# A hybrid decoder layer on one core: modulation units in two batches a gate round, the split counted in projection units, an opening in another order and a later token store

## The diff under test

There are four parts.

1. M_ORDER goes. The eight modulation units of a gate round run in two batches of four: units 0 to 3 between projection units 3 and 4, units 4 to 7 behind unit 7, directly before `turn_mods`. SyncE issues batch 0 ahead of slab 4 and batch 1 behind slab 7.
2. ScalarE and VectorE count the lead in projection units: at unit n they split unit n + 2, on ScalarE ahead of the sigmoid of unit n. The second and third products of gate and branch go to a tile `mt` of their own. Round 0's extra work hangs on units 0 to 5.
3. The opening is reordered: tile 0 runs before the parameter rows, its turn in the middle of tile 1; the later turns come two units into the next tile, tiles alternate between two banks (`ADA_BANK`: Y and BA). The bias table is made after tile 1, in two banks and three strips of 32 partitions instead of six banks, and is copied by two instructions after ScalarE's squares and tile 1. Slabs 0 to 3 of the projections are loaded behind units 1, 3, 5 and 7 of the last tile. Unit 1's split comes later, between the last slices of h.
4. The token store `d_x` waits for the split of projection unit 8 and not for tile 6.

```diff
 def gate_slabs (SyncE)
+            for n in range(4):
+                slab(Unit(U_M, 8, it, n), w_in, 8 * (n % 2), it * P + (COL_G + n // 2 * D))
...
+            for n in range(AG):
+                ada_load(slots[:, n], it + HEAD, n, b_in[n], a_used, it * 8 + (8 * HEAD - AG + 1 + n))
+            for n in (4, 5):
+                slab(Unit(U_M, 8, it, n), w_in, 8 * (n % 2), it * P + (COL_G + n // 2 * D))
...
+            slab(Unit(U_M, 8, it, 7), w_conv_br, 0, it * P, k=4)
+            for n in range(AG):
+                ada_load(slots[:, n], it + HEAD, n + AG, b_in[n], a_used, it * 8 + (8 * HEAD + 1 + n))
 SyncE, opening
-                if n == HEAD - 1 and l in (3, 7):
-                    u = l // 4
-                    slab(Unit(U_QKV, 4, 0, u), w_in, 8 * u, 0)
-        for l in (2, 3):
-            slab(Unit(U_QKV, 4, 0, l), w_in, 8 * (l % 2), P)
+                if n == HEAD - 1 and l % 2:
+                    u = l // 2
+                    slab(Unit(U_QKV, 4, 0, u), w_in, 8 * (u % 2), u // 2 * P, free=True)
 GpSimd
-        gp.wait_ge(b_out, 6)
-        gp.dma_start(d_bias, brows).then_inc(bias_st, 16)
+        gp.wait_ge(b_out, 2)
+        for g in range(G):
+            gp.dma_start(d_bias[:, g, :], brows[32 * g:32 * g + HG, :]).then_inc(bias_st, 16)
         gp.wait_ge(x_out, 17)
-        gp.wait_ge(a_used, 8 * (HEAD - 1))
+        gp.wait_ge(w_lo, Unit(U_QKV, 4, 0, 8).lo_done)
         gp.dma_start(d_x, xT.rearrange("p k t -> p (k t)")).then_inc(xT_st, 16)
 def gates (ScalarE)
-            for l in range(16):
-                kind, n = M_ORDER[(l + 2) % 16]
-                if kind == 0:
...
-                    hi(Unit(U_M, 8, it, n + 8 * ((l + 2) // 16)))
+            for n in range(8):
+                if n == 4:
+                    act.wait_ge(w_attn, it * 16 + 16)
+                lead(U_M, 8, it, n)
+                if n in (1, 3, 5):
                     act.wait_ge(w_used, Unit(U_M, 8, it, n).used)
...
+            act.wait_ge(a_used, it * 8 + (8 * HEAD + 8))
+            act.wait_ge(mod_tr, it + (HEAD + 1))
+            nc.scalar.copy(mod_rows, BA).then_inc(mod_row, 1)
 def gates (VectorE)
-            for l in range(14):
-                leads(l)
+            for l in range(6):
+                lead(U_M, 8, it, l)
...
-                        leads(14)
-                        leads(15)
+                        lead(U_M, 8, it, 6)
...
-                    o = half(dst, hf) if n == 0 else half(sg[:, i, :], hf)
+                    o = half(dst, hf) if n == 0 else half(mt[:, n - 1, :], hf)
...
-                    step.settle()
-                    dve.tensor_tensor(dst, dst, sg[:, i, :], ALU.add).then_inc(br_out, 1)
+                    dve.tensor_tensor(dst, dst, mt[:, n - 1, :], ALU.add).then_inc(br_out, 1)
...
+            lead(U_M, 8, it, 7)
             mod_columns(dve, it + HEAD, it + (HEAD + 1))
...
+        gates(0, {0: [sample_probs, lambda: pool(0)], 1: [lambda: pool(1)], 2: [probs_columns, lambda: pool(2)],
+                  3: [lambda: sample_outputs(0), lambda: sample_outputs(2), lambda: pool(3)],
+                  4: [lambda: sample_outputs(4), lambda: sample_outputs(6), sample_columns, lambda: group(0), lambda: group(1)],
+                  5: [lambda: group(2), lambda: group(3), branch_lo]})
 TensorE
+        def ada_batch(slots, it, part):
+            if part == 0:
+                pe.wait_ge(mod_row, it + (HEAD + 1))
+            for n in range(AG):
+                pe.wait_ge(b_in[n], it * 32 + 16 * (part + 1))
+                for k in range(2):
+                    kk = 2 * (AG * part + n) + k
+                    strip = 32 * (kk % 4)
+                    m = pe.matmul(BA[strip:strip + 32, :], cF[:, kk, :], slots[:, n, k, :],
+                                  start=(kk < 4), stop=(kk >= 12), skip_group_check=True)
+                m.then_inc(a_used, 1)
...
+        pe.wait_ge(c_split, 2)
+        head_units(0, 0, 8)
         pe.wait_ge(row_in, 16 * 7)
...
+        head_units(1, 0, 4)
+        turn_mods(0)
+        head_units(1, 4, 8)
+        pe.wait_ge(bias_in, 32)
+        for n0, n1, bank in ((0, 385, X[:, 1, :]), (385, BW, Y[:, 1, :])):
+            for g in range(G):
+                m = pe.matmul(bank[32 * g:32 * g + 32, 0:n1 - n0], relb[:, g, :], onehot[:, g, n0:n1], start=True, stop=True)
...
+            if n == 3:
+                pe.wait_ge(b_out, 2)
...
+        head_units(2, 0, 2)
+        turn_mods(1)
         pe.wait_ge(diag_done, 1)
...
+        head_units(2, 2, 8)
+        for n in range(3, HEAD):
+            head_units(n, 0, 2)
+            turn_mods(n - 1)
+            head_units(n, 2, 8)
+        turn_mods(HEAD - 1)
 def gates (TensorE)
+            chunk(U_M, 8, it, 0, X, x_free, it * 3 + C_M)
             behind(1)
+            chunk(U_M, 8, it, 2, Y, y_free, it * 3 + C_M, between=lambda: behind(2))
+            behind(3)
+            ada_batch(slots, it, 0)
+            chunk(U_M, 8, it, 4, X, x_free, it * 3 + (C_M + 1), between=lambda: behind(4))
+            behind(5)
...
             branch(u, Y, y_free, it * 3 + (C_M + 2), 0, 6, 4).then_inc(w_used, 1)
+            ada_batch(slots, it, 1)
             turn_mods(it + HEAD)
...
+        gates(0, a0raw, {1: lambda: pe.wait_ge(ptail_out, 2), 2: probs_columns,
+                         3: lambda: (sample_values(0), sample_values(2)),
+                         4: lambda: (sample_values(4), sample_values(6), last_gathers(), group(0)),
+                         5: lambda: (group(1), group(2), group(3))})
```

More of the change, by code:

```diff
@@ L84, in constants @@
     for row in range(P):
-        if row % 32 < 27:
+        if row % 32 < 9:
             sel[row, row % 32 % 9] = 1
@@ L347, in sync_program @@
                     slab(Unit(U_PC, 16, it, 2 * c + l), w_in, 8 * l, it * 256 + col)
[L348 to L363, removed]
@@ L572, in head_tile @@
             act.wait_ge(mod_tr, n + 1)
-            nc.scalar.copy(mod_rows, BA).then_inc(mod_row, 1)
+            nc.scalar.copy(mod_rows, ADA_BANK[n % 2]).then_inc(mod_row, 1)
         def squares(blocks):
@@ L593, in scalar_program @@
         head_tile(1)
+        act.wait_ge(b_mm, 1)
+        nc.scalar.copy(brows[:, 0:385], X[0:32 * G, 1, 0:385]).then_inc(b_out, 1)
+        nc.scalar.copy(brows[:, 385:BW], Y[0:32 * G, 1, 0:BW - 385]).then_inc(b_out, 1)
         act.wait_ge(rb_mm, 1)
@@ L602, in scalar_program @@
             if q == 3:
-                for l in range(2):
-                    hi(Unit(U_QKV, 4, 0, l), first=True)
+                hi(Unit(U_QKV, 4, 0, 0), first=True)
             act.wait_ge(h_pre, 5 * q + 1)
@@ L609, in scalar_program @@
                 k = 4 * q + i
+                if k == KD - 2:
+                    hi(Unit(U_QKV, 4, 0, 1), first=True)
                 act.wait_ge(h_pre, 5 * q + i + 2)
@@ L808, in norm_root @@
         act.activation(dst[:, HALF:T], X[:, 1, 0:HALF], ACT.Sqrt, bias=eps, scale=1.0 / D).then_inc(done, 1)
-    BIAS_MM = [(g, n0, n1) for g in range(G) for n0, n1 in ((0, 385), (385, BW))]
-    BIAS_BANK = [BS, BO, X[:, 0, :], X[:, 1, :], Y[:, 0, :], Y[:, 1, :]]
+    ADA_BANK = [Y[:, 0, :], BA]
     X_BANK = [X[:, 0, :], BS, BO, X[:, 1, :]]
@@ L873, in vector_program @@
             if q == 3:
-                for l in range(2):
-                    lo(Unit(U_QKV, 4, 0, l))
+                lo(Unit(U_QKV, 4, 0, 0))
             dve.wait_ge(mod_out, 2 * q + 3)
@@ L889, in vector_program @@
                 k = 4 * q + i
+                if k == KD - 1:
+                    lo(Unit(U_QKV, 4, 0, 1))
                 if i < 4:
@@ L1412, in chunk, with head_units @@
                     between()
-        def ada_full(slots, landed, count, n, j):
-            if j == 0:
-                pe.wait_ge(mod_row, n + 1)
-            pe.wait_ge(landed, count)
-            for k in range(2):
-                kk = 2 * j + k
-                m = pe.matmul(BA[32 * (kk % 4):32 * (kk % 4) + 32, :], cF[:, kk, :], slots[:, k, :],
-                              start=(kk < 4), stop=(kk >= 12), skip_group_check=True)
-            m.then_inc(a_used, 1)
+        def ada_batch(slots, it, part):
[9 more added lines that the diff above has]
+                m.then_inc(a_used, 1)
+        def head_units(n, j0, j1):
+            if j0 == 0 and n >= 2:
+                pe.wait_ge(mod_row, n)
+            for j in range(j0, j1):
+                pe.wait_ge(a_in[j], 16 * (n + 1))
+                for k in range(2):
+                    kk = 2 * j + k
+                    strip = 32 * (kk % 4)
+                    m = pe.matmul(ADA_BANK[n % 2][strip:strip + 32, :], cF[:, kk, :], araw[:, j, k, :],
+                                  start=(kk < 4), stop=(kk >= 12), skip_group_check=True)
+                m.then_inc(a_used, 1)
         def turn_mods(n):
@@ L1431, in turn_mods @@
             m.then_inc(mod_tr, 1)
-        def head_tile(n):
-            for l in range(8):
-                ada_full(araw[:, l], a_in[l], 16 * (n + 1), n, l)
-            turn_mods(n)
```

(7 more changed lines are left out.)

114 lines of the change are left out of this document (35 added, 79 removed).

## The computation

```python
mod = (jax.nn.silu(c) @ w_ada + b_ada).reshape(nb, N_MOD, 1, D_MODEL)   # 9 rows x 12288, 6 groups of 2048
h = rms_norm(x, norm_g[0]) * (1 + mod[:, 1]) + mod[:, 0]
q, k, v, p, gb, gc, hc, gl = jnp.split(h @ w_in, SPLITS, axis=-1)
...
gates = jax.nn.sigmoid(gl.reshape(nb, t, N_BRANCH, D_MODEL))
merged = gates[:, :, 0] * br_a + gates[:, :, 1] * br_b + gates[:, :, 2] * br_c
x = x + mod[:, 2] * rms_norm(merged @ w_o, norm_g[1])
```

## Baseline

| | |
|---|---|
| median of 3 executions | 3398.83 us (3395.74 to 3401.34) |
| the profiled execution | 3399.94 us, span in the profile 3398.4 us |
| mean granted clock of TensorE in it | 0.968 of 2.4 GHz |
| busy: TensorE, VectorE, ScalarE, GpSimd | 3181.3, 1303.3, 866.7, 101.6 us |
| opening, to the first projection product | 0 to 152.1 us |
| gate rounds 1 to 15 | 762.5 to 1565.5 us |

### One profiled run, no edit

The page is one execution under the profiler, slowest core; times in us unless marked ns, Lnnn a source line. Parts: engine busy times, 40 slices in busy tenths (PEclk is TensorE's granted clock), DMA queues, the critical chain, the costliest instruction groups (busy, mean ns, idle before and its releaser), DMA issues.

```text
span 3398.4 us, 61430 instructions
## 1 busy us (share of the span) xinstructions
PE 3181.3 (94%) x25171; PEld 3004.7 (88%) x25171; DVE 1303.3 (38%) x2101; ACT 866.7 (26%) x1286; POOL 101.6 (3%) x188
## 2 busy tenths in 40 slices
PE   6699999979999999998989999999999999999998
PEld 2399988868888888888988999999999999999997
DVE  2222344542222222224356444344443444434445
ACT  2122222211211112113234322323223222232323
POOL 1000001000000000000000000000000000000000
PEclk9899999989999999999998999999999999999999
DMA  8843323335454535445323232232332323223233
GB/s 290 315 128 101 107 58 114 97 109 159 130 169 131 165 118 164 139 143 168 89 70 99 89 98 89 84 98 85 94 94 84 98 85 94 89 88 93 89 94 126
DMA packets 520980, 402.18 MB, mean 118 GB/s; under 512 B 15158, under 2 KB 461818, under 8 KB 519956
## 3 DMA queue, kind: packets, MB, share of 16 engines
q1 hardware_dynamic: 509298, 356.77, 34.3%
q0 software_dynamic: 11504, 42.65, 3.5%
HBM read 383.66 MB, written 20.24 MB: 119 GB/s over the span
## 4 chain that ended last, share of the span: by engine, by line
PE 73%; DVE 3%; ACT 1%; issue 1%; DMA 0%; ACTq 0%; DVEq 0%
PE X L1386 10%; PE X L1387 10%; PE X L1388 10%; PE Y L1386 9%; PE Y L1387 9%; PE Y L1388 9%; PE BA L1421 1%; PE BA L1386 1%; PE BT L1388 1%; PE BO L1388 1%; PE BA L1388 1%; PE BA L1387 1%; PE BT L1387 1%; PE BS L1386 1%; PE BT L1386 1%; PE BS L1388 1%
## 5 line engine op out<-in xcount | busy, mean ns | idle before, releaser
L1386 PE MATMUL X<-hH,whi 128*128 128x260 f32 x3232 | 943.0, 292 | 56.6 <-DVE wlo L821 30.9
L1387 PE MATMUL X<-hL,whi 128*128 128x260 f32 x3232 | 930.3, 288 | 0.0
L1388 PE MATMUL X<-hH,wlo 128*128 128x260 f32 x3232 | 929.0, 287 | 0.0
L821 DVE TENSOR_TENSOR wlo<-raw,whi 128x1024 fp32r<-128x1024 f32 x492 | 592.3, 1219 | 784.7 <-ACT whi L561 782.8
L1386 PE MATMUL Y<-hH,whi 128*128 128x260 f32 x2720 | 774.0, 285 | 0.0
L1387 PE MATMUL Y<-hL,whi 128*128 128x260 f32 x2720 | 768.4, 282 | 0.0
L1388 PE MATMUL Y<-hH,wlo 128*128 128x260 f32 x2720 | 768.0, 282 | 0.0
L1386 PEld LDWEIGHTS X<-hH,whi 128*128 128x128 f32 x3232 | 626.6, 194 | 90.3 <-DVE wlo L821 42.9
L561 ACT CAST whi<-raw 128x1024 fp32r<-128x1024 f32 x492 | 500.8, 1048 | 759.2 <-PE X L1388 330.9
L1388 PEld LDWEIGHTS X<-hH,wlo 128*128 128x128 f32 x3232 | 626.7, 194 | 0.0
L1387 PEld LDWEIGHTS X<-hL,whi 128*128 128x128 f32 x3232 | 626.6, 194 | 0.0
(11 more groups left out here) (402 smaller groups left out, 3827.6 us busy)
## 6 DMA issues: line engine op xcount, KB each, us to landing
raw<-in_w_up SPq DMA_DIRECT2D x176, 512.0 KB, 4.0
raw<-in_w_in SPq DMA_DIRECT2D x164, 512.0 KB, 4.5
braw<-in_w_ada SPq DMA_DIRECT2D x120, 512.0 KB, 4.5
raw<-in_w_down SPq DMA_DIRECT2D x88, 512.0 KB, 3.5
araw<-in_w_ada SPq DMA_DIRECT2D x64, 512.0 KB, 9.7
raw<-in_w_o SPq DMA_DIRECT2D x32, 512.0 KB, 4.1
k_s<-in_cache_kv_w POOLq DMA_DIRECT2D x48, 128.0 KB, 4.0
d_x<-xT POOLq DMA_DIRECT2D x1, 4160.0 KB, 15.9
```

Of the source, the lines that this page charges most:

```text
L821: dve.tensor_tensor(wlo[u.spl], raw[:, u.raw, :], whi[u.spl], ALU.subtract).then_inc(w_lo, 1)
L1386: pe.matmul(ps, h, xh, start=first, stop=False)
L1387: pe.matmul(ps, h, xl, start=False, stop=False)
L1388: return pe.matmul(ps, l, xh, start=False, stop=last)
```

## Expected

TensorE, busy 94%, was taken as the bound, losing time to waits and low clock; the DMA limits the opening. Gate rounds 99, round 0 10, opening 32 and its clock 1 sum to 142 us: 3257 us, range 3234 to 3300.

## Measured

New time over old: 0.9611, so faster.

The changed kernel takes 3266.2 us (median of 4 runs, 3262.1 to 3269.3), the kernel before 3397.6 beside it: ratio 0.9611, 95% interval 0.9594 to 0.9628. That is 131 us less; 142 were forecast. The profiled execution took 3266.1 us, with a span of 3264.6 and a mean granted clock of 0.982; the spans differ by 133.8.

A forecast was written before the change was run, and what follows sets the result against it.

The forecast's parts named there:

- Lead in projection units: Gate rounds: casting two projection units ahead, before the sigmoid, removes both TensorE waits for `wlo` a round, 58.6 us in all.
- clock: Gate rounds: with the waits gone, 24 of some 32 us lost to the lower clock return, bounds 5 and 30.
- Rival A: Gate rounds: batches and the turn's wait still drop the clock once a round; 24 us stay lost, 3281 us; chance 0.12.
- Batches and turn: Gate rounds: two batches of four save 28 us; the turn's bare wait for the copied row costs 12 us.
- Opening: Up to the first projection product: 12 from refill plus 22.4 from moved store and tables, less 2.7 for slabs: 32 us earlier.
- "-12" for the earlier refill: Opening: taking the first modulation tile as it lands refills slots at once, bringing unit 24 from 69.71 to 57.4 us.
- The store in the projections: Projections: store and tables now run beside slabs, the next slab landing just in time: 0 us, bounds 0 and 15.
- if TensorE waits for slabs anywhere: Whole kernel: a sign that the forecast is wrong; no TensorE stall was expected between 155 and 200 us.
- rival B: Projections: the collision moves with the store, two or three slabs 5 us late each; 15 us, 3272 us; chance 0.11.
- Round 0: First gate round: rearranged sample work and batching save 10 us, bounds 0 and 16; awaited cached values cost as before.
- Rivals C: Gate rounds: one `wlo` wait stays in each round, keeping 29 us and half the clock's 24; 3298 us; chance 0.08.
- D: Gate rounds: slab 4, behind four modulation loads, lands late each round; slower than before, 3439 us; chance 0.03.

The follow-up runs named there:

- unit_lead: Kernel before with only the lead counted in projection units, modulation units left in five visits, opening untouched: 3310.5 us, ratio 0.9729.
- store_early: Changed kernel with the wait of the token store and tables put back to that of before (tile 6): 3292.2 us, ratio 0.9681.
- values_spread: Changed kernel with the samples' cached values read in four places in round 0 instead of two pairs: 3272.6 us, ratio 0.9626.

## Review

### Why the prediction was right, and where it was off

**Lead in projection units.** "Both waits go: -58.6 us in all" is what unit_lead and the profile show. The term for the **clock** was too small: "I take 24 back; bounds 5 and 30". The lead gave 92.9 - 58.6 = 34 us beyond the waits, over the upper bound and about the whole of the loss that the 0.96 stood for. The step that failed was to keep 8 of the 32 us, as clock that lies in the waits themselves or does not return; the granted clock is 1.00 in unit_lead with five visits, and 1.00 in the changed kernel with two batches and a 0.8 us wait of the turn. The Trainium skill, TensorE: Matmul & The Clock Gate, "HAM oscillation", lays such a loss to idle gaps between bursts; the prediction's sum by that rule, 6 us lower, was nearer than my 24. Rival A is excluded by these runs.

**Batches and turn.** Forecast 28 and 12; measured 1.79 x 15 = 26.9 and 0.92 x 15 = 13.8. The waits in the list are 0.8 each, as taken. Unit 7's need for Y cost nothing: no such wait is listed.

**Opening.** "The store and the tables cost 22.4" held: 23.3 in the old order. "-12" for the earlier refill did not: with the store away the new order is worth 5.6 us, and with the 2.7 of the two further slabs added back, 8. The working had the pause under the token transposes, while the eight slots are full, but it ended later than worked: most slots were to be free at 57 and unit 27 in at 61.5. By the trace SyncE issued units 24 and 25 at 56.0 and 56.4 and the next at 59.5 to 60.4, and unit 27 landed at 64.8. The DMA moved 174 GB/s from 50 to 60 and 341 in the ten behind. The two changes seem to share their gain, for the new order alone gave 0.6, as if the bytes ahead of the last loads set the end there; the old opening scatters by 6 us, so this is not shown. Forecast 118 to 121, measured 123.2.

**The store in the projections.** "the next slab lands just in time: I take 0, bounds 0 and 15" failed. Slabs issued at 173.7 to 185.3 landed after 20 to 29 us where the step allowed about 20, so the first of them was late, and TensorE stood for 4 to 5 us and ran at clocks of 0.70 and 0.62 around it. By the prediction's own sign ("if TensorE waits for slabs anywhere") this step is wrong. It costs about 7 us, inside the bounds; this is rival B in half its size. The stage table shows 2.5 of them, because the kernel before was slow there in its own profile. The Trainium skill, DMA: Bandwidth & Descriptors, "Queues, rings and completion order", has each DMA engine take turns between queues packet by packet, from which the prediction drew that slabs would fare worse than modulation loads. The traces show no sign of it: in store_early a slab issued at 103.1 landed after 33.7 us and a modulation unit issued at 104.1 after 33.9. Both stand in one queue and no run here changes the size of a packet, so it is not tested.

**Round 0.** "two loads of cached values that are awaited cost as before" is the step that failed. The end of the round came out as worked: 13 us between units 5 and 6 were forecast, 13.4 measured, 19.9 before. The waits for the values did cost as before, 5.3 us in either kernel; the clock behind them did not. The values cost 11.4 us more than in the old order, and the windows lay 8.7 of them to the lower clock. Why waits of 4.2 and 1.1 us leave less of the round at the lower clock than waits of 3.2 and 2.1, and whether the single modulation units of the old order had a part in it, is not shown: values_spread put the reads apart and won nothing, as its first read met another wait. Which placing would give the ten back stays open.

**Rivals C and D.** No `wlo` wait stays in a round, and slabs 4 and 5 are never awaited there. The sum was 142 for 131: 7 too little in the rounds, 12 too much in round 0, 4 in the opening, 2.5 for the store in the projections, and some 3 came back behind the gates, within the scatter there.

### What to carry to other kernels

Count an engine's lead in the units that the bound engine waits for, not in places of a mixed schedule. When a transfer is moved out of a place where it collides, work out the landing of every load it meets in the new place, and split it if it can be split. When small work is moved, compare the clock behind the waits and not only their sum: in round 0 the waits for the values stayed at 5.3 us, and the values' loss to the clock rose from 0.6 to 9.3, which took back what the shorter end of the round had gained.

### What was not expected of the hardware

The clock loss of the gate stage hung wholly on thirty waits of 1.95 us: without them it was 1.00 in every variant, though a 0.8 us wait of the turn (47.50 us period) or five visits of small products (48.37) remained. In the opening 8000 KB of stores cost 28.3 us and 3840 KB of them 13.5, both 3.5 us per 1000 KB (3.0 to 3.5 by the scatter), where the 387 GB/s that the loads alone moved would take 2.6 for 1000 KB of 1024 bytes each.
